# v rows gathered as two experts of 64 tokens, gathers started at an earlier head

## The edit

- A gather of v rows no longer fetches one slot for 128 tokens but two slots (experts) for 64 tokens. ScalarE moves indices and weights between the partition halves (`regroup`), and VectorE turns 8 slots' weights into 8 matrices of 128 x 64 at once. TensorE adds two gathers into the two halves of the output's partitions, one in each column group.
- `SLOT0` goes from 41 to 31 and `LAG` from 12 to 20; branches, outputs and the experts' choice move to earlier steps, and for u rows there are four buffers from the start, since the merged gates no longer lie in one of them.
- GELU and gate weights are computed for 16 slots at once, not for 4.
- The 16 cache copies are issued by GpSimd, all once the first weight chunk is in, in 512 pieces each instead of 64; the loads of the branch weights stand earlier in the SyncE queue.

```diff
-SLOT0, LAG = 41, 12
+SLOT0, LAG = 31, 20
+
+
+G = 2
+R = P // G
...
-    return 34 + 3 * h if t == 0 else SLOT0 + 22 + 25 * (t - 1) + 3 * h
+    return 26 + 3 * h if t == 0 else SLOT0 + 26 + 24 * (t - 1) + 3 * h
...
-    put(SLOT0 + 12, "post", TILES - 1)
-    for t, (a, b, c, d, e) in {0: (23, 25, 27, 29, 30), 1: (41, 42, 43, 43, 44), 2: (45, 46, 47, 47, 48),
-                               SAMPLE: (49, 50, 51, 51, 52), 3: (54, 55, 56, 56, 57)}.items():
+    put(SLOT0 + 17, "post", TILES - 1)
+    for t, (a, b, c, d, e) in {0: (19, 20, 21, 21, 22), 1: (33, 34, 35, 35, 36), 2: (40, 41, 42, 42, 43),
+                               SAMPLE: (44, 45, 46, 46, 47), 3: (48, 49, 50, 50, 51)}.items():
...
-                               (5, "weigh")):
+                               (5, "weigh"), (5, "spread"), (6, "index")):
...
+    for n in range(NHEADS):
+        put(SLOT0 + 4 * n + 4, "gelu", n)
+        put(SLOT0 + 4 * n + 5, "wq", n)
+        put(SLOT0 + 4 * n + LAG - 2, "turn_w", n)
+        for half in range(2):
+            put(SLOT0 + 4 * n + 2 * half + LAG - 1, "diag", n, half)
...
-U_AT, U_FILL, U_OLD = ring(TILES * SLOTS + DEC, lambda s: (0, 1, 3)[s % 3] if s < EARLY else s % UR)
+U_AT, U_FILL, U_OLD = ring(TILES * SLOTS + DEC, lambda s: s % UR)
...
-        mT = XS[:, 4 * D:5 * D].rearrange("p (k n) -> p k n", k=KO)
+        mT = oT + [KD[:, 0:KO * DEC].rearrange("p (k n) -> p k n", k=KO)]
...
-        diag = [Z[:, j // 2, 2 * D + (j % 2) * P:2 * D + (j % 2 + 1) * P] for j in range(8)]
+        diag = [Z[:, SAMPLE, j * 512:j * 512 + 8 * R].rearrange("p (s c) -> p s c", s=8) for j in range(2)]
+        wq = [Z[:, 2 + n // 8, 2 * D + n % 8 * TOPK:2 * D + (n % 8 + 1) * TOPK] for n in range(16)]
+        eVu = [Z[:, t, 2 * D:2 * D + SLOTS].bitcast(u32) for t in range(2)]
...
-            copies = [(c[b], o[b]) for b in range(DEC) for c, o in ((cak, aks), (cav, avs))]
-
-            def copy_a(times=1):
-                for _ in range(times):
-                    src, dst = copies.pop(0)
-                    n = (PAST - 1) * WA // 64
-                    sp.dma_start(dst[0:PAST - 1, :].rearrange("s n -> (s n)").rearrange("(a n) -> a n", n=n),
-                                 src[1:PAST, :].rearrange("s n -> (s n)").rearrange("(a n) -> a n", n=n)).then_inc(S["copies"], 16)
...
-            emptied(sp, "gate", GATES - ALL, 0)
-            sp.dma_start(g_scratch, GT[0:DEC, SAMPLE, :]).then_inc(S["g_out"], 16)
+            filled(sp, "gate", GATES - ALL - 1, 0)
+            sp.dma_start(w_ab[:, 0:4, :], w_a_v).then_inc(S["wab_in"], 16)
             filled(sp, "gate", GATES - 1, 0)
-            sp.dma_start(w_ab[:, 0:4, :], w_a_v).then_inc(S["wab_in"], 16)
             sp.dma_start(w_ab[:, 4:8, :], w_b_v).then_inc(S["wab_in"], 16)
             sp.wait_ge(S["sO"], DEC)
             sp.dma_start(w_out, w_o_v).then_inc(S["wout_in"], 16)
+            emptied(sp, "gate", GATES - ALL, 0)
+            sp.dma_start(g_scratch, GT[0:DEC, SAMPLE, :]).then_inc(S["g_out"], 16)
...
+            pool.wait_ge(S["w_in0"], 16)
+            for b in range(DEC):
+                for src, dst in ((cak, aks), (cav, avs)):
+                    n = (PAST - 1) * WA // 512
+                    nc.gpsimd.dma_start(dst[b, 0:PAST - 1, :].rearrange("s n -> (s n)").rearrange("(a n) -> a n", n=n),
+                                        src[b, 1:PAST, :].rearrange("s n -> (s n)").rearrange("(a n) -> a n", n=n))\
+                        .then_inc(S["copies"], 16)
...
-                if s == EARLY:
-                    filled(pool, "out", 3, 1, 0)
+                if s == 0:
+                    filled(pool, "out", 0, 1, 0)
...
+                if s < TILES * SLOTS and s % TOPK == 0:
+                    pool.wait_ge(S["vi"], s // TOPK + 1)
                 if V_OLD[s] is not None:
-                    pool.wait_ge(S["v_used"], V_OLD[s] + 1)
+                    pool.wait_ge(S["v_used"], V_OLD[s] // QUAD + 1)
                 pool.nop(nofuse=True)
-                gather(V[V_AT[s]], pv, expert(s), v_landed[V_AT[s]])
+                gather(V[V_AT[s]], pv, expert_v(s), v_landed[V_AT[s]])
...
-                    for j in range(QUAD):
-                        s = QUAD * v + j
-                        if s >= 8:
-                            act.wait_ge(S["v_used"], s - 7)
-                        nc.scalar.activation(diag[s % 8], ident[:, :], ACT.Copy, scale=wq[:, v % 16, j:j + 1])\
-                            .then_inc(S["diag"], 1)
+            def gelu(n):
+                if n >= 4:
+                    act.wait_ge(S["w"], n - 3)
+                act.wait_ge(S["u_used"], TOPK * (n + 1))
+                nc.scalar.activation(gelus[:, n % 4, :], dots[:, n % 4, :], ACT.Gelu).then_inc(S["gelu"], 1)
+
+            def regroup(dst, src, done):
+
+                for j in range(G):
+                    for e in range(G):
+                        last = nc.scalar.activation(dst[R * e:R * e + R, j:TOPK:G], src[R * j:R * j + R, e:TOPK:G], ACT.Copy)
+                last.then_inc(done, 1)
...
+                    elif stage == "spread":
+                        t, h = at
+                        n = PH * t + h
+                        act.wait_ge(S["chosen"], n + 1)
+                        if n >= 2:
+                            act.wait_ge(S["vi"], n - 1)
+                        regroup(eV[:, n % 2, :], eF[:, h * TOPK:(h + 1) * TOPK], S["eV"])
+                    elif stage == "turn_w":
+                        n = at[0]
+                        act.wait_ge(S["w"], n + 1)
+                        if n >= 2:
+                            act.wait_ge(S["diag"], 2 * n - 2)
+                        regroup(wS[:, n % 2, :], wq[n % 16], S["wS"])
...
-                    weights = diag[s % 8] if t < TILES else WM[:, s - TILES * SLOTS, :]
...
+                pe.wait_ge(S["diag"], v // 2 + 1)
+                for first in range(0, QUAD, G):
+                    for j in range(G):
+                        s = QUAD * v + first + j
+                        pe.wait_ge(v_landed[V_AT[s]], 16 * V_FILL[s])
                     for c in range(2):
-                        last = nc.tensor.matmul(b[c][0:n, :], weights, V[V_AT[s]][:, c * CHUNK:(c + 1) * CHUNK],
-                                                start=False, stop=final, skip_group_check=True)
-                    last.then_inc(S["v_used"], 1)
+                        for j in range(G):
+                            s = QUAD * v + first + j
+                            last = nc.tensor.matmul(b[c][R * j:R * j + R, :], diag[v // 2 % 2][:, s % 8, :],
+                                                    V[V_AT[s]][:, c * CHUNK:(c + 1) * CHUNK],
+                                                    start=False, stop=s % SLOTS >= SLOTS - G, skip_group_check=True)
+                last.then_inc(S["v_used"], 1)
...
+            def index(t, h):
+                n = PH * t + h
+                dve.wait_ge(S["eV"], n + 1)
+                if t >= 2:
+                    dve.wait_ge(S["v_used"], TILE_Q * (t - 2) + 4 * (h + 1))
+                V_.tensor_copy(eVu[t % 2][:, h * TOPK:(h + 1) * TOPK], eV[:, n % 2, :]).then_inc(S["vi"], 1)
+
+            def weights(n):
+                dve.wait_ge(S["gelu"], n + 1)
+                dve.wait_ge(S["gated"], n + 1)
+                if n == 8:
+                    dve.wait_ge(stored[3], 64)
+                if n >= 16:
+                    dve.wait_ge(S["wS"], n - 15)
+                h = n % PH
+                V_.tensor_tensor(wq[n % 16], gelus[:, n % 4, :], gate_all[:, n // PH % 2, h * TOPK:(h + 1) * TOPK], ALU.mult)\
+                    .then_inc(S["w"], 1)
+
+            def diagonals(n, half):
+                m = 2 * n + half
+                dve.wait_ge(S["wS"], n + 1)
+                if m == 0:
+                    dve.wait_ge(S["onorm"], 2 * TILES)
+                if m >= 2:
+                    dve.wait_ge(S["v_used"], 2 * m - 2)
+                V_.tensor_tensor(diag[m % 2], idG[:, :].unsqueeze(1).to_broadcast([P, 8, R]),
+                                 wS[:, n % 2, 8 * half:8 * half + 8].unsqueeze(2).to_broadcast([P, 8, R]), ALU.mult)\
+                    .then_inc(S["diag"], 1)
```

More of the change, by code:

```diff
@@ L35 @@
 GATES = 4 * ALL
-SLOT0, LAG = 41, 12
+SLOT0, LAG = 31, 20
+G = 2
+R = P // G
+NHEADS = TILES * PH
 UQ = (TILES * SLOTS + DEC) // QUAD
@@ L105, in layout @@
             for lag, stage in ((0, "query"), (0, "query_out"), (1, "score"), (1, "score_out"), (2, "lists"), (3, "sums"), (4, "pick"),
-                               (5, "weigh")):
+                               (5, "weigh"), (5, "spread"), (6, "index")):
+                if t == SAMPLE and stage in ("spread", "index"):
+                    continue
                 put(x + lag, stage, t, h)
     put(head_at(SAMPLE, PH - 1) + 6, "sample_turn_lists")
+    for n in range(NHEADS):
[4 more added lines that the diff above has]
+            put(SLOT0 + 4 * n + 2 * half + LAG - 1, "diag", n, half)
     for t in range(TILES):
@@ L127 @@
```

(90 more changed lines are left out.)

## The program it belongs to

```python
oa, ob, state = mix_fn(qa, ka, va, qb, kb, vb)
ya = oa.reshape(n, s, WIDTH_A) @ w_a
yb = ob.reshape(n, s, WIDTH_B) @ w_b
merged = jax.nn.sigmoid(ga) * ya + jax.nn.sigmoid(gb) * yb
h = x + merged @ w_o
hn = rms_norm(h, g_ffn)
y = h + peer(hn, w_pq, sub_keys, u_tab, v_tab)      # then rms_norm with norm_final

def peer(xn, w_q, sub_keys, u_tab, v_tab):          # xn: tokens x 1024
    q = (xn @ w_q).reshape(t, PEER_HEADS, 2, PEER_HALF)
    s = jnp.einsum('thpc,pnc->thpn', q, sub_keys)
    top_s, top_i = lax.top_k(s, PEER_TOPK)
    cand_s = top_s[:, :, 0, :, None] + top_s[:, :, 1, None, :]
    cand_e = top_i[:, :, 0, :, None] * N_KEYS + top_i[:, :, 1, None, :]
    best_s, best_j = lax.top_k(cand_s, PEER_TOPK)   # over the 256 candidates
    experts = take_along_axis(cand_e, best_j)       # 8 heads x 16 experts for each token
    gates = jax.nn.softmax(best_s, axis=-1)
    act = gelu(einsum('cd,ced->ce', xn, u_tab[experts]))
    return einsum('ce,ced->cd', gates * act, v_tab[experts])
```

## The kernel as it stood

| | before |
|---|---|
| median of 3 runs | 2228.16 us |
| lowest, highest | 2211.72, 2232.78 us |
| profiled execution | 2215.58 us (span 2213.8 us) |
| TensorE (PE) busy | 1812.0 us (82%) |
| VectorE (DVE) busy | 1162.8 us (53%) |
| ScalarE (ACT) busy | 528.1 us (24%) |
| GpSimd (POOL) busy | 1113.0 us (50%) |
| DMA moved | 688.70 MB, mean 311 GB/s |

### Its profile

One profiled execution on the slowest core, in us unless ns is written; L12 is line 12 of the kernel. 1 busy time (PEld: TensorE's weight loads), 2 busy tenths in 40 slices (PEclk: granted clock), 3 DMA queues, 4 the chain that ended last, 5 costly groups with the idle time before them and its releaser, 6 DMA issues.

```text
span 2213.8 us, 19896 instructions
## 1 busy us (share of the span) xinstructions
PE 1812.0 (82%) x5562; PEld 897.7 (41%) x5562; DVE 1162.8 (53%) x3267; ACT 528.1 (24%) x1286; POOL 1113.0 (50%) x1049
## 2 busy tenths in 40 slices
PE   6999969987786775788887888877788788887798
PEld 4444436554442332343443434433443434443233
DVE  1015530136455544467767777666677767775510
ACT  1002341332232111122223122132222312222111
POOL 0000000002122434777777777777777777776763
PEclk9999988798888888999999999999999999999999
DMA  6985952795244649999999999999999999999996
GB/s 210 329 305 174 322 165 67 275 304 181 96 144 142 247 162 350 409 387 390 373 376 377 381 391 376 366 350 372 373 390 381 373 363 389 388 381 407 386 363 227
DMA packets 191582, 688.70 MB, mean 311 GB/s; under 512 B 20633, under 2 KB 32569, under 8 KB 190425
## 3 DMA queue, kind: packets, MB, share of 16 engines
q0 software_dynamic: 149760, 545.33, 65.3%
q1 hardware_dynamic: 41712, 142.10, 18.7%
HBM read 682.82 MB, written 72.65 MB: 341 GB/s over the span
## 4 chain that ended last, share of the span: by engine, by line
PE 41%; DMA 18%; issue 16%; POOL 13%; DVE 8%; ACT 3%; SPq 1%; DVEq 0%; POOLq 0%; ACTq 0%
PE bank L793 15%; DMA arena<-in_peer_u_dram,e_all 8%; POOL arena L483 7%; PE bank L699 6%; POOL XS L483 5%; PE bank L806 4%; PE bank L912 4%; DMA PP<-in_peer_v_dram,e_all 3%; PE bank L892 3%; DMA arena<-in_peer_v_dram,e_all 3%; PE bank L871 2%; DMA XS<-in_peer_u_dram,e_all 2%; DMA WR<-out_dram 1%; PE bank L723 1%; PE bank L756 1%
## 5 line engine op out<-in xcount | busy, mean ns | idle before, releaser
L793 PE MATMUL bank<-arena 128*128 128x512 f32 x1536 | 743.3, 626 | 176.9 <-DMA arena<-in_peer_v_dram,e_all 114.3
L483 POOL DMA_INDIRECT XS<-in_peer_u_dram,e_all x378 | 376.6, 996 | 776.0 <-DVE e_all L1138 503.3
L1156 DVE SCALAR_TENSOR_TENSOR XS<-XS,GT 128x1024 f32<-128x1024 f32 x378 | 455.9, 1223 | 231.1 <-DMA XS<-in_peer_u_dram,e_all 230.6
L793 PEld LDWEIGHTS bank<-arena 128*128 128x128 f32 x1536 | 290.1, 198 | 608.9 <-issue 365.3
L483 POOL DMA_INDIRECT arena<-in_peer_v_dram,e_all x384 | 400.0, 1042 | 135.0 <-issue 106.0
L793 PE MATMUL bank<-PP,arena 128*128 128x512 f32 x512 | 265.0, 647 | 111.9 <-ACT arena L580 67.1
L1156 DVE SCALAR_TENSOR_TENSOR arena<-arena,GT 128x1024 f32<-128x1024 f32 x134 | 164.1, 1225 | 189.5 <-DMA arena<-in_peer_u_dram,e_all 189.5
L544 ACT ACTIVATE XS<-bank 128x256 f32<-128x256 f32 (+2 forms) x100 | 40.6, 416 | 808.8 <-PE bank L912 546.0
L483 POOL DMA_INDIRECT arena<-in_peer_u_dram,e_all x134 | 158.2, 1181 | 116.8 <-DVE arena L1156 79.6
L793 PEld LDWEIGHTS bank<-PP,arena 128*128 128x128 f32 x512 | 95.5, 199 | 244.2 <-issue 157.2
L483 POOL DMA_INDIRECT PP<-in_peer_v_dram,e_all x128 | 158.9, 1241 | 44.2 <-issue 37.3
(11 more groups left out here) (184 smaller groups left out, 1569.7 us busy)
## 6 DMA issues: line engine op xcount, KB each, us to landing
out_dram<-in_cache_a_k_dram SPq DMA_DIRECT2D x8, 4094.0 KB
out_dram<-in_cache_a_v_dram SPq DMA_DIRECT2D x8, 4094.0 KB
WR<-in_w_in_dram SPq DMA_DIRECT2D x8, 2048.0 KB, 9.6
GT<-in_w_peer_q_dram SPq DMA_DIRECT2D x8, 1024.0 KB, 5.6
WR<-in_w_peer_q_dram SPq DMA_DIRECT2D x4, 2048.0 KB, 25.0
arena<-in_peer_v_dram,e_all POOLq DMA_INDIRECT x384, 6.3
XS<-in_peer_u_dram,e_all POOLq DMA_INDIRECT x378, 6.2
GT<-in_x_prompt_dram SPq DMA_DIRECT2D x8, 512.0 KB
```

Source lines behind the costliest of these rows:

```text
L483: nc.gpsimd.indirect_dma_start(dst, None, table, bass.IndirectOffsetOnAxis(ap=idx, axis=0))\
L793: last = nc.tensor.matmul(b[c][0:n, :], weights, V[V_AT[s]][:, c * CHUNK:(c + 1) * CHUNK], start=False, stop=final, skip_group_check=True)
L1156: V_.scalar_tensor_tensor(u, u, 1.0, hidden[q // TILE_Q], ALU.mult, ALU.mult, accum_out=dots[:, q % 16, j:j + 1]).then_inc(S["u_used"], 1)
```

## Timing with the edit

Slower: a run takes 3.4% more time than it did.

The changed kernel took 2300.36 us (median of 10 runs, 2295.08 to 2316.71) against 2229.54 us for the kernel before. The ratio is 1.0343, with a 95% interval of 1.0307 to 1.0380: slower, by about 71 us. The profiled execution has a span of 2293.5 us.

A forecast was written before the change was run, and what follows sets the result against it. DMA engines, not TensorE, bound the kernel after about 900 us. Full stretch sooner 85, more gathers left minus 13, lighter end plus 10, crowding minus 5: 77 us off 2228 us. Predicted 2152 us, range 2110 to 2205 us.

The forecast's parts named there:

- The way to the other side: Whole kernel: copies starve early loads by 50 us or more and v buffers release coarsely; about 2240 us; slower had 0.04.
- The coarser release: Over 1300 us of gathers: v buffers released four at a time leave DMA engines 3% short, 40 us.
- the 5 us for crowding: First 250 us: cache copies moved forward crowd the weight and cache loads, 5 us taken off the gain.
- a sum of 77 us: Whole kernel: 82 us less from the gather terms, reduced by 5 us for early crowding, from 2228 us.
- The lead: Start of the full DMA stretch: 85 us sooner, at 765 us, less 13 us for more gathers left.
- The 85 us: Up to 850 us: about five quads of v matmuls, 25 us, and about 60 us of waits, no longer beforehand.
- the five quads: TensorE work by 850 us: about five quads of v matmuls the old kernel had done additionally, 25 us.
- The lighter end: Last 114 us, where TensorE is busy for 102 us: halving the v matmuls pays there, 10 us gained.
- 948 and 938 gathers left: Start of the full DMA stretch: 948 gathers left after the change against 938 before, costing 13 us more.
- halving the v matmuls would not matter in the full stretch: Full DMA stretch: fewer v matmuls only widen TensorE's idle time behind v rows, if column groups overlap.

## Looking back

### Why the prediction was wrong

**The cause of the slowdown is the early DMA traffic, which I had priced at 5 us.** The prediction saw that the cache copies, moved forward, would crowd the early weight and cache loads. It took off 5 us, with the argument that DMA time is not short before 500 us, as a DMA share of 0.14 at 350 to 400 us showed. But room over a long stretch does not help a load that is needed at once. GpSimd issued all the copies from 19 to 27 us. With all 67 MB of copies queued, a weight chunk of 2 MB landed after 174 us instead of 8, TensorE stood still for 139 us, and the attention, the choice of experts and the gathers all came later. Some of it was given back: the gate matmuls began 142 us later than before and ended 115 us later, at 518 us, mostly because TensorE waited 2 us in that stage where it had waited 22 us before. Why it waited less is open. That the copies were through by then is not enough to explain it: with the copies cut into packets of 4 KB, 15 of the 16 were issued by 44.5 us and the DMA share was 0.60 from 200 to 400 us, and the stage took 219 us, near the 220 us before, against 194 us in the changed kernel. With the copies alone put back into the other queue the changed kernel took 2197.8 us, 103 us less; with the copies alone moved, the old kernel took 2337.1 us, 110 us more. Both of them together say that without the copies' move the change would have been a gain, if a small one: 2197.8 us is 1.3% below the kernel before.

**The mechanism is the size of the packets, not the number of bytes.** From 60 to 110 us each of the two queues got 307 packets. The copies' packets of data had 64 KB, although the change cuts each copy into 512 pieces of 8 KB: the pieces are adjacent in memory. The weights' packets had 2 KB, so they got 4.6% of the engines. With the copies broken into packets of at most 4 KB, issued by the same engine at the same place, the two queues again got equal numbers (761 and 754 from 48 to 60 us), but now a third of the engines went to the loads; the chunks landed in 19 to 29 us, TensorE worked 180 of the first 200 us, and the kernel took 2188.1 us. In the Trainium skill, "DMA: Bandwidth & Descriptors", section "Queues, rings and completion order", stands that an engine takes turns between its queues packet by packet, and the equal counts agree, if what the profile counts as a packet is what the page means. The same page of the Trainium skill says in its section "SWDGE vs HWDGE vs iDMA" that a packet preferably has at most 4096 B; here the trace shows 64 KB, and the measurement decides.

**The way to the other side was named, but priced and weighed too low.** The prediction's counter-case had the copies starving the early loads for 50 us or more, together with v buffers released four at a time that left the DMA engines 3% short, and ended at 2240 us; slower got a chance of 0.04. The starvation was near three times as long and was enough by itself. The coarser release was not what counted: in the stretch of full DMA engines GpSimd waited 3.4 us for v buffers in the kernel with 4 KB packets, against 10.0 us before. The step that failed is the 5 us for crowding, and with it taking the average DMA share of a stretch as a measure of how long one load inside it would take.

**What the forecast said of the rest was right in kind, and the gain was half as large.** It expected the stretch of full DMA engines to begin 85 us sooner, at 765 us, and a sum of 77 us. In the changed kernel with its copies in small packets of 4 KB, the time fell by 39 us from 2227.4 us (26 to 52 us by the 95% interval). Of its terms:

- The lead. The old kernel had issued 94 gathers by 850 us; the one with small packets had as many by 790 us. That is a lead of 60 us; the forecast, 85 us less 13 us for fewer gathers done, made it 72 us. The 85 us were 25 us of v matmuls that need not be done by then, and 60 us of waits for rows. Both were mis-sized: TensorE was busy for 715 us by 850 us before and for 666 us by 790 us with small packets, 49 us less, of which the v matmuls are 46 (91 of them against 16, not the five quads, 40 matmuls, of the forecast); its idle time fell by only 11 us, from 135 to 124 us. Its waits for v rows did fall, from 21 to 6 us; other waits grew.
- The mixed stretch, in which u and v rows are gathered. Of 1040 gathers, 897 took from 850 to 2114 us before, 1.41 us each; 865 took from 790 to 2037 us with small packets, 1.44 us each. That costs 28 us that the forecast had at zero. The DMA engines moved 375 GB/s in that stretch against 382 before, at a share of 0.99 against 1.00. Which part of the new order causes it was not tried, and stays open.
- The lighter end, put at a gain of 10 us, was a loss. Before, the last 49 v gathers had the engines to themselves and took 79 us, 1.61 us each; now there are 81 of them, in 135 us, 1.67 us each, at a DMA share of 0.89. Gathers of v rows alone go slower than mixed ones, and the longer lag leaves 32 more of them: 32 x (1.67 - 1.41) = 8 us, and 49 x (1.67 - 1.61) = 3 us from the slower rate.

The lead of 60 us, less 28, 8 and 3, leaves 21 us at the last gather, which the trace shows: 2172 us against 2193 us. The profiled executions differ by 25 us in their spans and the medians by 39 us; the terms explain the first figure, not the second. The forecast's 948 and 938 gathers left should be 956 and 946 of 1040; its sum uses only their difference.

**That halving the v matmuls would not matter in the full stretch was right.** From 1000 to 1800 us TensorE was busy for 646 us before and for 509 us after, and the gathers issued were 571 and 568. The granted clock fell from 0.96 to 0.79 in that stretch, and that did not make the kernel slow: with the copies put back, and with the copies in small packets, it was 0.78 and 0.80 there, and both kernels were faster than the old one. Whether it has a part in the 28 us was not tried.

### What to carry to other kernels

When two DMA queues are busy, do not ask how many bytes they carry, but how large a packet each sends per turn: here a bulk copy with packets of 64 KB left a load with 2 KB packets some 5% of the engines, until the load was through. A bulk copy that nothing waits for belongs behind the urgent loads in their own queue (put between them, it still cost TensorE one wait of 24 us), or in pieces that are not adjacent in memory, of about the size of the urgent packets; cutting a contiguous copy into 512 adjacent pieces instead of 64 changed nothing. And idle DMA time further on is no reason to move a copy ahead of a load that is needed soon: the chunk here was issued at 43.9 us, and TensorE had run out of weights at 79.0 us.

### What the runs showed of the hardware that was not expected

- Two queues that both had work were served one packet for one packet, with copy packets of 64 KB (307 and 307 in 50 us; 302 and 303 in the old kernel with the copies alone moved) and of 4 KB (761 and 754 in 12 us).
- Copies of 4 MB came out in large packets from the 64-piece form and from the 512-piece form alike: of 191582 packets before, 1157 had 8 KB or more, and of 191574 after, 1150. With the copies as every other 4 KB, 127 of 207703 had: 1023 fewer, which for the 67 MB of copies makes 64 KB each.
- Packets of 4 KB between two places in DRAM cost no rate that matters: 353 GB/s over the first 200 us with small packets, weight loads included, against 335 and 340 GB/s in the first and second 100 us of the changed kernel.
- The column groups do work side by side. At a granted clock of 1.00 eight v matmuls of the old form, of 128 columns, took 8 x 0.42 = 3.4 us (100 of them in 42.5 us), and eight of the new form, 64 columns in two groups, 1.94 us, as this line of the timeline of the kernel after shows (start, length):

```profile
2244.93 1.94 PE L823 MATMUL bank<-arena 128*64 128x512 f32 x8 [1.25 <-DMA arena<-in_peer_v_dram,arena]
```
